# Low parts of the value weights made by GpSimd in the experts' first eight rounds, and value groups of latent routing dealt out anew

## What was changed

In rounds 0 to 7 the subtraction that makes the low part of each of a round's two blocks of value weights leaves VectorE and stands in GpSimd's stream, ahead of the round's fifth and ninth gather; it waits there for the high part. In latent routing the number of value groups that TensorE takes in each part is read from a table (8, 8, 8, 8, 6, 4, 4, and four after the last part, where it was 8 in six parts and 2 in the last), and GpSimd's share of them is halved for the second half of the units.

```diff
+    VALUES_IN_PART = {(0, 1): 8, (1, 0): 8, (1, 1): 8, (2, 0): 8, (2, 1): 6, (3, 0): 4, (3, 1): 4}
...
+                        taken = VALUES_IN_PART.get((a, c), 0) // 4 + (ct < VALUES_IN_PART.get((a, c), 0) % 4)
...
-                            if k == KD // 2 - 1 and (a or c):
-                                values(1)
+                            if k == KD // 2 - 1:
+                                values(taken // 2)
...
-                        if a or c:
-                            values(1)
+                        values(taken - taken // 2)
...
                 steps(c, unit)
-                values(2)
+                values(2 if unit < UNITS // 2 else 0)
...
-                for what, j, n, t in moves:
+                low_at = {4: 0, 8: 1} if mode == "keys" else {}
+                for step, (what, j, n, t) in enumerate(moves):
+                    if step in low_at:
+                        e = low_at[step]
+                        pool.wait_ge(v_hi_ready, 2 * r + e + 1)
+                        pool.sem_inc(passed, 1)
+                        nc.gpsimd.tensor_tensor(v[parity][1][:, e, :], v_raw[:, e, :], f32(v[parity][0][:, e, :]),
+                                                ALU.subtract).then_inc(v_ready, 1)
...
                 def split_v(e):
-                    if not last:
+                    if not last and mode != "keys":
...
-            walk(dve, body)
+            def finish(k):
+                if isinstance(k, int) and k < 0:
+                    dve.wait_ge(v_ready, 2 * FIRST)
+
+            walk(dve, body, finish)
```

## What the kernel has to compute

```python
def peer_ffn(x, w_q, sub_keys, u, v):
    q = (x @ w_q).reshape(N, PEER_HEADS, 2, PEER_D_HALF)          # 8 heads
    s = jnp.einsum('nhpd,pkd->nhpk', q, sub_keys)                 # 128 keys a half
    s_top, i_top = lax.top_k(s, PEER_TOPK)                        # 16 of 128
    cand = s_top[:, :, 0, :, None] + s_top[:, :, 1, None, :]
    best, best_pos = lax.top_k(cand.reshape(...), PEER_TOPK)
    expert = idx1 * N_KEYS + idx2                                 # 128 experts a token, of 16,384
    g = softmax(best)
    act = gelu(einsum('cd,ced->ce', x_c, u[e_c]), approximate=False)
    return einsum('ce,ced->cd', g_c * act, v[e_c])
```

## The kernel as it stood

| what | value |
|---|---|
| time, median of 3 | 3675.76 us (3674.75 to 3680.61) |
| the profiled execution, its span | 3665.55 us, 3663.7 us |
| busy share of the span, PE / DVE / ACT / POOL | 85% / 71% / 29% / 54% |
| busy in 1890 to 1940 us (key rounds), PE / DVE / ACT / POOL | 40.92 / 44.55 / 10.04 / 30.81 of 50 us |
| busy in 1200 to 1250 us (latent routing), PE / DVE / ACT / POOL | 42.27 / 35.18 / 4.18 / 41.02 of 50 us |
| first scores copied of parts (2,0), (2,1), (3,0), (3,1) of latent routing | 1294.43, 1348.82, 1404.16, 1440.35 us |
| four query tiles without value groups, part (0,0) | copies at 1059.48, 1066.16, 1073.03, 1079.89 us |

### Profiler output for the unedited kernel

How to read it: one execution, slowest core, us unless ns; L and a number is a source line. 1 busy time by engine, 2 the same in 40 slices (tenths; PEclk the granted TensorE clock), 3 DMA queues, 4 the chain that set the end, 5 groups by cost and what they waited for, 6 DMA issues and landing times. The chain is left out here.

```text
span 3663.7 us, 47623 instructions
## 1 busy us (share of the span) xinstructions
PE 3126.2 (85%) x15281; PEld 2059.2 (56%) x15281; DVE 2619.1 (71%) x5938; ACT 1071.4 (29%) x1912; POOL 1982.8 (54%) x1770
## 2 busy tenths in 40 slices
PE   6875999698979897476588999989999999998994
PEld 4654445465433333355466666666676667666663
DVE  2328687797656768989688777877787778775446
ACT  4631244464110011477122222222222222222122
POOL 0002555354338885553564676767677667775443
PEclk9987999898989999799799999999999999999997
DMA  9341876676859994499987999999999999999996
GB/s 332 140 145 65 277 258 231 201 231 234 298 188 334 329 312 160 171 359 335 370 322 265 397 394 381 403 365 405 389 404 405 377 376 407 397 405 354 362 351 240
DMA packets 408633, 1133.04 MB, mean 309 GB/s; under 512 B 34040, under 2 KB 125432, under 8 KB 408368
## 3 DMA queue, kind: packets, MB, share of 16 engines
q0 software_dynamic: 221184, 805.40, 58.9%
q1 hardware_dynamic: 170880, 314.44, 23.8%
q10 hardware_dynamic: 16432, 11.50, 1.0%
HBM read 1077.51 MB, written 53.71 MB: 309 GB/s over the span
## 5 line engine op out<-in xcount | busy, mean ns | idle before, releaser
L2443 POOL DMA_INDIRECT exp_value_row<-in_v_rows,exp_v_id x512 | 626.0, 1223 | 258.3 <-issue 157.9
L2494 DVE CUSTOM_DVE_ANT_0 edge_row<-edge_row,edge_x 128x1024 f32<-128x1024 f32 x424 | 516.9, 1220 | 217.4 <-DMA edge_row<-in_u_rows,edge_u_id 183.4
L2435 POOL DMA_INDIRECT edge_row<-in_u_rows,edge_u_id x424 | 469.9, 1108 | 317.0 <-DVE edge_dot L2494 141.0
L384 POOL DMA_INDIRECT ahead_row<-in_u_rows,keep_expert_id x256 | 327.9, 1281 | 334.9 <-DVE keep_dot L394 272.5
L2340 PE MATMUL exp_o_ps<-exp_v_hi,exp_w_hi 128*128 128x512 f32 x1024 | 338.0, 412 | 110.8 <-DVE keep_acc L2555 106.1
L2325 PE MATMUL exp_a_ps<-exp_xT_hi,exp_u_hi 128*128 128x512 f32 x1024 | 412.0, 402 | 18.7 <-DVE exp_u_lo L2463 9.3
L2325 PE MATMUL exp_a_ps<-exp_xT_lo,exp_u_hi 128*128 128x512 f32 x1024 | 404.6, 395 | 0.5 <-issue 0.3
L2325 PE MATMUL exp_a_ps<-exp_xT_hi,exp_u_lo 128*128 128x512 f32 x1024 | 403.1, 394 | 0.3 <-issue 0.3
L2555 DVE TENSOR_TENSOR keep_acc<-exp_o_ps,keep_acc 128x1024 f32<-128x1024 f32 x256 | 311.2, 1220 | 122.8 <-PE exp_o_ps L2340 92.2
L394 DVE CUSTOM_DVE_ANT_0 ahead_row<-ahead_row,ahead_x 128x1024 f32<-128x1024 f32 x256 | 304.6, 1220 | 89.2 <-DMA ahead_row<-in_u_rows,keep_expert_id 85.2
L2340 PE MATMUL exp_o_ps<-exp_v_lo,exp_w_hi 128*128 128x512 f32 x1024 | 325.4, 400 | 0.0
(11 more groups left out here) (402 smaller groups left out, 5356.5 us busy)
## 6 DMA issues: line engine op xcount, KB each, us to landing
exp_v_raw<-in_v_rows SPq DMA_DIRECT2D x128, 512.0 KB
edge_u_raw<-in_uT SPq DMA_DIRECT2D x128, 512.0 KB
exp_g_raw<-scratch_g SPq DMA_DIRECT2D x128, 256.0 KB
scratch_g<-place_grid SPq DMA_DIRECT2D x3, 8192.0 KB, 57.5
proj_ctx_mod_slab<-in_w_mod SPq DMA_DIRECT2D x8, 2048.0 KB, 15.5
heads_early_room<-in_w_in SPq DMA_DIRECT2D x10, 1024.0 KB, 10.6
mod_slab<-in_w_mod SPq DMA_DIRECT2D x4, 2048.0 KB, 18.0
queries_slab<-in_w_q SPq DMA_DIRECT2D x4, 2048.0 KB, 40.7
```

The source lines that it names most:

```text
L384: nc.gpsimd.indirect_dma_start(out=ahead.row[:, n % KEY_RING, :], out_offset=None, in_=io["u_rows"], in_offset=bass.IndirectOffsetOnAxis(a ...
L2435: nc.gpsimd.indirect_dma_start(out=row, out_offset=None, in_=io["u_rows"], in_offset=bass.IndirectOffsetOnAxis(ap=u_id[:, parity, j:j + 1] ...
L2443: nc.gpsimd.indirect_dma_start(out=value_row[:, 4 * (j % 2) + t, :], out_offset=None, in_=io["v_rows"].rearrange("a b n -> (a b) n"), in_o ...
L2494: nc.vector.tensor_tensor_reduce(out=row, in0=row, in1=x, scale=1.0, scalar=0.0, op0=ALU.mult, op1=ALU.add, accum_out=dot[:, parity, j:j + ...
```

## A guess before measuring

VectorE was taken to set the key rounds' pace, with GpSimd's late gathers stalling it: 3675.8 + 78 (72 for rounds 2 to 7, some 6 for round 1) - 12 (latent routing) = 3742 us, range 3708 to 3772.

## Timing with the edit

New time over old: 1.0163, so slower.

The change makes the kernel slower. Ten runs gave a median of 3740.03 us (3733.09 to 3766.65) where the kernel before gave 3683.49 us in ten (3667.57 to 3694.68): a ratio of 1.0163, 95% interval 1.0138 to 1.0188, or 56.5 us more. The profiled execution took 3714.01 us, its span is 3712.2 us, 48.5 us more than the span before.

What follows compares the result with a forecast made beforehand.

Steps and rivals of the forecast that it cites:

- VectorE sets the pace of a key round, 29.06 us: Experts' first eight rounds: VectorE repeats its round in 29.06 us, standing only 2 to 3 us of it.
- The fifth gather lands 11.8 us after the start of the high part, the ninth near 26: Key rounds: GpSimd subtracts in 2.36 us, then a gather lands 8.3 us after issue, at 11.8 and near 26.
- VectorE wants those rows at 4.6 and 18.5 us, so it stands 7 us twice: Key rounds: two stalls of 7 us; less 2.3 removed, a round grows about 12 us.
- 18 us of VectorE's own work saved: Key rounds: moving two low parts removes 2 x 1.14 us of issue interval a round, 18 us in eight.
- Latent routing gives 12 us back: Latent routing: fewer value groups bring the last parts' scores 18 us forward; some is given back, leaving -12 us.
- The strongest way to the other side: gathers landing in 3 us: Key rounds: with fewer gathers outstanding both stalls nearly vanish, time about 3652 us; chance of faster 0.08.

## Review

### Why the prediction was right, and where its terms were off

**The main cause.** The time went because GpSimd lost its lead of a round over VectorE. Its new subtractions wait for a high part of the current round, and the gathers queued behind them wait too: the first four of a round were still issued 12 us and more ahead of their use, the fifth and the ninth only about 6 us ahead. With the low parts alone on GpSimd, placed as in the change, the key rounds took 66.0 us longer; with the same subtractions placed one round later among the gathers, they took 14.1 us longer, and VectorE waited for no row between 1840 and 1960 us. The traces before and after the whole change show the same stretch 68.5 us longer, and the medians 56.5 us (3740.03 against 3683.49). The medians of the two halves tried alone come to the same: 62.2 us more for the low parts and 6.1 less for routing, 56.1 together, though the interval of each is wide.

**The forecast of 3742 us** was 2 us from the median, and its direction and mechanism held. The median of before was 3675.76 us when it was made and 3683.49 us in the ten runs compared, so the forecast rise of 66 us stands against 56.5 measured. That it came within 2 us is luck: the rise was 9.5 us too large, and the median of before had moved up by 7.7. Term by term:

- *VectorE sets the pace of a key round, 29.06 us.* It does: with nothing added but GpSimd's two waits the round went from 29 us to between 32 and 34.5 us, and nearly all of the difference was VectorE's waits for rows (4.2 of 4.7 us in the round read).
- *The fifth gather lands 11.8 us after the start of the high part, the ninth near 26.* Measured in one round: 11.1 us (1849.40 to 1860.47) and 24.5 us (to 1873.87). Here two errors met and nearly cancelled. The gather behind a subtraction was ready 6.3 us after its issue and not 8.3; the subtraction took 3.3 to 3.4 us in this round and not 2.36.
- *VectorE wants those rows at 4.6 and 18.5 us, so it stands 7 us twice.* This is the step that was mis-sized. It wanted them at 6.8 and 20.2 us, and stood 4.2 us twice. The prediction left out that VectorE would be held while GpSimd subtracts: a dot of 1.22 us took 3.40 and 3.37 us. Waits of 8.5 us and 4.3 us in the two long dots make 12.8 us lost, against 14 forecast; with 2.3 us of work taken away the round grew by 10.7 us (29.06 to 39.73), not 12.
- *18 us of VectorE's own work saved.* Taken away, but worth nothing: each low part moved saved VectorE 1.14 us and cost it 2.2 us in the operation beside it. That is why even the well-placed version was slower than before, by a ratio of 1.004 (1.0016 to 1.0064).
- *Latent routing gives 12 us back.* The stage ended 12.0 us earlier in the trace of the change and 9.1 us earlier in that of the dealing alone. The timed runs of the dealing alone (3677.93 against 3684.02 us, ratio 0.9959 to 1.0016) can't tell that from nothing. In the four traces with the old routing the end of the stage moved by 4.0 us at most, so the gain in the stage stands clear of that. The way to it was not quite as forecast: the last parts' first scores were to come 18 us forward, from two groups fewer and then four. The second last part's came 22.2 us forward (1404.16 to 1381.95), the last part's only 13.9 (1440.35 to 1426.48), since the last part takes four groups in place of two, which the forecast left out. That the last groups and the transposes behind them give some back was as forecast.
- *The strongest way to the other side: gathers landing in 3 us.* Not seen. The quickest gather read was ready 4.35 us after its issue, in the kernel where GpSimd only waits, and even there the key rounds took 31.0 us longer.

**How the parts add up.** The waits alone cost 31.0 us and the well-placed subtractions 14.1 us, 45 together; the change's low parts cost 66.0. The other 21 us, about 3 us a round in seven, I put down to their meeting: each subtraction of 3.3 us stands between the high part and the gather. That follows from the order in the queue, but no run shows its size by itself, and by the medians the rest is less (62.2 - 27.3 - 18.4 = 16.5 us). The fifth gather was also ready later after its issue behind a subtraction (5.1 to 6.4 us in five rounds) than behind a bare wait (4.35 to 4.6 us in five rounds). But behind the bare wait the sixth was ready only after 5.4 to 6.5 us, so the subtraction need not be what made it late; this was not tried.

### What to carry to other kernels

Where an engine issues transfers ahead of time, keep out of its queue, before them, work that waits for a result of the present round: here that took the lead of eight gathers in each round of twelve. Put such work where its input is already there, even a round later. Before moving work between VectorE and GpSimd, look for a place in the trace where both already work on rows of SBUF at once: if one stands while the other runs, the move can cost more than it takes off, as here (2.2 us against 1.14). Read the lead of a queue in the timeline (which round's gather is being issued while which round is computed) before adding a wait to it.

### What the runs showed of the hardware beyond what I expected

GpSimd's subtraction and VectorE's operations with two inputs in SBUF did not overlap in the rounds read. With the change, a dot recorded from 1851.68 for 3.40 us lay over a subtraction recorded to 1854.00; its last 1.1 us, close to a dot's usual 1.22, come after that end. The subtraction in turn began at 1850.64, while a dot was running, and took 3.36 us, where the one that ran while VectorE stood took 2.35. The Trainium skill, in "SBUF — State Buffer", section "Who interferes with whom", says that a VectorE instruction with two SBUF inputs contends with a GpSimd instruction that reads SBUF, that the ports they share are an exclusive lock, and that issue order decides who blocks. On the contention the traces here agree: beside 14 of the change's 16 subtractions in the key rounds one VectorE operation with two inputs in SBUF is 2.1 to 2.2 us longer than usual. On the order they are less plain. With the subtractions placed a round later, VectorE's record began at 1867.34 and GpSimd's at 1867.64, and yet it was VectorE that was held (3.74 us) and GpSimd that took its short time (2.35 us); the recorded start does not always tell who has the ports.

A gather of 128 rows of 4 KB that VectorE waited for took 4.35 us from issue to use at its quickest, 4.9 to 6.5 us behind a subtraction, and up to 8.0 us in the kernel where GpSimd only waits (1875.08 to 1883.12). The Trainium skill, in "DMA: Bandwidth & Descriptors", section "Anatomy of one DMA — SWDGE (gpsimd) path", gives 2.0 us plus the bytes over 436,000 for a transfer of that path, an estimate of 3.2 us for these 512 KB. Measured here beside other traffic it is more, and the measurement decides.
